# Attention beside paged decode: the value products of a head's last row tile move ahead of the decode scores on TensorE

## The edit

In the steps with g = 3 (`TT` is 4) TensorE makes `row_values(n - 1)`, three products for row tile q = 2 of the head, before `cache_scores(n - 1)`; in the other steps the order stays. No operation is added, removed or resized, and no other engine's program is touched.

```diff
                 if n == 1:
                     pe.wait_ge(s_qpd, 64)
+                if g == TT - 1:
+                    row_values(n - 1)
                 if n >= 1:
                     cache_scores(n - 1)
-                if n >= 1:
+                if n >= 1 and g < TT - 1:
                     row_values(n - 1)
                 if s >= 1 and g == 2:
                     turn_weights(s - 1)
```

## The program it belongs to

```python
def _attend_block(q_lat, q_pe, c_kv, k_pe, q_pos, k_pos):
    s = (jnp.einsum('bqhc,bkc->bhqk', q_lat, c_kv)
         + jnp.einsum('bqhr,bkr->bhqk', q_pe, k_pe)) * ATTN_SCALE
    s = jnp.where(k_pos[None, None, None, :] <= q_pos[None, None, :, None], s, -jnp.inf)
    p = jax.nn.softmax(s, axis=-1)
    return jnp.einsum('bhqk,bkc->bqhc', p, c_kv)
# MLA_H = 8 heads, 8 decode rows, 16 pages of 128 positions for each decode row
```

## The kernel as it stood

| what | before |
| --- | --- |
| median of 3 runs | 1052.84 us (1052.14 to 1054.67) |
| time of the profiled execution | 1053.58 us |
| span of the profiled execution | 1051.8 us |
| TensorE busy over the span | 984.9 us, 94% |
| VectorE, ScalarE, GpSimd busy | 522.1, 354.5, 88.4 us |
| TensorE's share of the chain that ended last | 85% |
| mean granted TensorE clock | 0.974 |
| the loop of 32 steps | 819 to 966 us of the span |
| TensorE busy in 895 to 914 us, about one head of the loop | 18.33 of 19.00 us |
| VectorE and ScalarE busy in the same stretch | 9.61 and 9.14 us |

### Profiler output for the unedited kernel

One profiled execution on the slowest core, in us unless ns is written; L12 is line 12 of the kernel. 1 busy time (PEld: TensorE's weight loads), 2 busy tenths in 40 slices (PEclk: granted clock), 3 DMA queues, 4 the chain that ended last, 5 costly groups with the idle time before them and its releaser, 6 DMA issues.

```text
span 1051.8 us, 23991 instructions
## 1 busy us (share of the span) xinstructions
PE 984.9 (94%) x10507; PEld 707.7 (67%) x10507; DVE 522.1 (50%) x1008; ACT 354.5 (34%) x732; POOL 88.4 (8%) x146
## 2 busy tenths in 40 slices
PE   3889999999999999999898999999899999999996
PEld 1467767776776777777554678887665777766566
DVE  3985455554645555464674544674103545443106
ACT  2232333234233332423311344433222454443102
POOL 0011010111101001110100120000010001000101
PEclk9698999999999999999999999999998999999989
DMA  8602040220404022040352743026252024324002
GB/s 351 272 2 81 2 152 15 84 83 3 165 2 164 4 85 82 13 155 2 118 214 82 284 177 145 0 83 271 94 168 56 39 102 158 145 106 156 1 1 82
DMA packets 20136, 110.33 MB, mean 105 GB/s; under 512 B 7224, under 2 KB 11968, under 8 KB 13888
## 3 DMA queue, kind: packets, MB, share of 16 engines
q1 hardware_dynamic: 14144, 85.18, 21.6%
q0 software_dynamic: 2304, 20.97, 5.4%
q10 hardware_dynamic: 3584, 2.65, 0.8%
HBM read 102.27 MB, written 5.19 MB: 102 GB/s over the span
## 4 chain that ended last, share of the span: by engine, by line
PE 85%; DVE 5%; DMA 3%; ACT 3%; issue 2%; SPq 1%; ACTq 0%; DVEq 0%
PE pj L1040 22%; PE pj L1506 7%; PE pj L1427 6%; PE pj L1592 3%; PE pj L1278 3%; PE pj L1657 3%; PE bk L969 2%; PE bk L1644 2%; DMA XM<-in_ada 2%; PE bk L1572 2%; PE pj L1447 2%; PE bk L1161 2%; PE bk L1151 2%; PE pj L1676 2%; PE bk L1628 2%
## 5 line engine op out<-in xcount | busy, mean ns | idle before, releaser
L1040 PE MATMUL pj<-XM,ring 128*128 128x260 f32 x992 | 256.3, 399 | 2.8 <-DVE R L1955 2.0
L1040 PEld LDWEIGHTS pj<-XM,ring 128*128 128x128 f32 x992 | 178.8, 191 | 41.9 <-issue 11.1
L1506 PE MATMUL pj<-R,ring 128*128 128x256 f32 (+1 forms) x352 | 78.3, 384 | 0.0
L1506 PEld LDWEIGHTS pj<-R,ring 128*128 128x128 f32 x352 | 66.6, 190 | 10.9 <-issue 0.9
L679 ACT ACTIVATE arena<-ring 64x256 f32<-64x256 f32 x80 | 33.2, 415 | 79.1 <-DVE ring L2009 77.8
L2017 DVE TENSOR_TENSOR arena<-arena,bk 128x512 f32<-128x512 f32 x40 | 27.5, 688 | 63.2 <-PE bk L1161 63.1
L1988 DVE TENSOR_TENSOR ring<-bk,arena 128x512 f32<-128x512 f32 x32 | 22.1, 689 | 36.7 <-PE bk L1106 36.2
L910 ACT ACTIVATE arena<-bk,arena 128x128 f32<-128x128 f32 (+3 forms) x32 | 16.9, 528 | 52.4 <-DVE arena L2303 52.4
L2012 DVE TENSOR_TENSOR arena<-bk,arena 128x512 f32<-128x512 f32 x40 | 27.4, 685 | 13.7 <-PE bk L1151 13.7
L1278 PE MATMUL pj<-R,ring 128*128 128x512 f32 x64 | 32.7, 623 | 1.6 <-DMA ring<-in_w_out 1.6
L1427 PE MATMUL pj<-XM,R 128*128 128x384 f32 (+1 forms) x128 | 33.6, 424 | 0.0
(11 more groups left out here) (367 smaller groups left out, 1814.2 us busy)
## 6 DMA issues: line engine op xcount, KB each, us to landing
ring<-in_ada SPq DMA_DIRECT2D x10, 2048.0 KB, 8.3
ring<-in_w_in SPq DMA_DIRECT2D x8, 2048.0 KB, 7.3
XM<-in_ada SPq DMA_DIRECT2D x6, 2048.0 KB, 14.0
ring<-in_b_w_in SPq DMA_DIRECT2D x3, 2048.0 KB, 7.8
ring<-in_w_out SPq DMA_DIRECT2D x2, 2048.0 KB, 8.2
R<-in_xT SPq DMA_DIRECT2D x2, 1040.0 KB, 6.0
R<-in_xT SPq DMA_DIRECT2D x1, 2080.0 KB, 12.4
XM<-in_Sd SPq DMA_DIRECT2D x1, 2048.0 KB, 18.6
```

The source lines that it names most:

```text
L1040: last = mm(out, w[:, e, k, :], XM[:, e, k, a * HALF:(a + 1) * HALF], start=(k == 0), stop=(k == KT - 1))
L1506: last = mm(pj[:, v // 2 % 2, v % 2, 0:c.stop - c.start], w[:, k, e * P:(e + 1) * P], H1[:, k, c], start=(k == 0), stop=(k == KT - 1))
```

## A guess before measuring

The prediction took TensorE to bound the loop, busy 18.33 of every 19.00 us. Eight heads x 0.7 us = 5.6 us, so 1052.84 - 5.6 = 1047.2 us, range 1045.8 to 1050.0.

## Timing with the edit

The changed kernel took 1043.31 us (median of 5 runs, 1041.92 to 1046.97), beside 1052.84 us for the kernel of before (median of 5, 1049.84 to 1054.74).

What follows compares the result with a forecast made beforehand.

Steps and rivals of the forecast that it cites:

- the wait sits in the steps with g = 3: TensorE's decode scores wait there for ScalarE's copy of the turned pages, once a head, 5.8 us in all.
- the products fit the gap: In g = 3 steps, three value products started at about 901.3 us end near the moment the page copy lands.
- the decode scores start no later: In g = 3 steps, they begin at about 902.1 us as before; turning the rows follows at about 902.9, not 903.63.
- The size: In the loop, each head gains 0.65 to 0.75 us; 8 heads x 0.7 us = 5.6 us.
- the 5.8 us of recorded wait: Upper bound on the loop's gain, beside 8 x 0.77 = 6.2 us of moved products.
- nothing takes the gain back: In the loop, half idle ScalarE and VectorE move along with TensorE; no fixed time behind cancels the 5.6 us.
- the softmax chain of the next head's first tile: Strongest way to no gain, with page gathers: following steps held up, 1052.8 us; chance 0.12 for within 0.3%.
- the sum's last step: Whole kernel: the loop's 5.6 us taken from 1052.84 us gives 1047.2 us.

## Looking back

### Why the prediction was right in its mechanism and missed in its time

The main cause of the measured gain is the filled wait: TensorE's list held the decode scores at its head, waiting for ScalarE's copy of the turned pages, 5.8 us over eight heads, while three value products whose inputs were ready stood behind them. With the products ahead, 0.4 us of the wait is left and the loop, from the first start of the decode scores to the last, takes 139.9, 140.0 and 139.9 us in three profiles, in place of 145.7 in both profiles of before.

- That the wait sits in the steps with g = 3, the last of the four that a head has, because the next head's first prompt scores are short, was right: with the same move at g = 2 instead the loop changed by 0.4 us and the time by nothing measurable (ratio 0.9994).
- That the products fit the gap and the decode scores start no later was right: both orders start them 1.05 us after the prompt scores. With the three products cut to one of 8 columns the old order's loop fell by 4.0 us, and the new order's did not change (140.0 us): in the new order they run for nothing.
- The size was right inside the loop: 0.65 to 0.75 us a head was said, 5.6 us in all, and it measured 0.72 a head, 5.8 in all; with the move in four of the eight heads it was 2.9. That this equals the 5.8 us of recorded wait, which the prediction gave as a bound, is partly luck: the last head waited 1.1 us and gave 0.71, with 0.4 us of wait left, and the others gave 0.72 with a recorded wait of 0.67. What was gained is the time that the products had held TensorE, 0.77 us a head, less 0.05.
- That nothing takes the gain back was right: the softmax chain of the next head's first tile moved along with TensorE, and its only waits left in the loop are 0.4 us for this copy and 0.2 us that stood there before.
- What failed is the sum's last step, 1052.84 - 5.6 = 1047.2, with a range of 1045.8 to 1050.0. It put everything outside the loop at no change, without a reason, and the measured 1043.31 us lies under the range. In the traces of before and after 4.2 us of the difference lay before the loop and 1.7 us behind it, in instructions that the change does not touch; the profiled execution of the changed kernel was the fastest of its five. Executions of the unchanged kernel ran from 1049.6 to 1056.7 us, those of the changed one from 1041.9 to 1051.4. Three profiles of the changed kernel reached the loop at 814.8, 815.0 and 822.6 us: for the same instructions TensorE was busy 762.7, 761.9 and 770.6 us there, at a mean granted clock of 0.98, 0.99 and 0.97. Three timings of it lay 8.8, 8.5 and 5.7 us under before in the mean; the one measured first was a lucky one. The second and the third ran on different chips, but the spread is not one between chips: within the third alone six executions ran from 1042.8 us, at a mean granted clock of 0.983, to 1051.4 us, at 0.970.

So of the 9.5 us the loop gave 5.8, and the rest lies outside it, much of it chance. Two other kernels with the same loop lay less far under before in the mean: 6.4 us where the moved products were also cut to one of 8 columns (loop 140.0 us), and 6.0 us where the products at g = 2 went ahead too (139.6 us). All 17 executions of the changed kernel have a mean of 1045.4 us, standard error 0.7, against 1052.8 (59 executions, 0.2) before: 7.4 us. Whether the 1.6 us beyond the loop are more than chance, these runs can't tell: the part behind the loop took 85.4 or 85.5 us in the four whose loop ended first of the ten profiles that were taken of all kernels, and 87.0 or 87.1 us in the other six, so a shorter loop may help there too, but that was not tested by itself.

The Trainium skill, page "PSUM — Partial Sum Buffer", section "Engine vs sequencer instructions", says that TensorE's products start and complete in program order, though a weight load may overlap products under way. The traces agree: in the old order the ready products started only 0.78 us after the decode scores that had waited (902.08 and 902.86 us).

### What to carry to other kernels

Where an in-order engine waits at the head of its list for another engine's copy, look right behind that wait for work whose inputs are already stored; moved ahead it costs nothing as long as it ends before the copy does, and the gain is then about the time that it held the engine before, here 0.72 of 0.77 us a head. In this kernel the wait appeared where the work ahead of it was shortest, and the same move in a step without a gap gave nothing. And before a few microseconds of a whole-kernel time are credited to a change, cut the traces at the first and last instruction that the change reaches: the loop agreed to 0.1 us in three profiles of one kernel while what lay ahead of it differed by 7.8.

### What the runs showed of the hardware that was not expected

The granted clock of TensorE showed one of two levels, 1.00 (as over the whole loop) and 0.50 of full speed (as from 30 to 40 us of the trace of before), that is 2.4 and 1.2 GHz, or a mean of them over a window. The same instructions met it differently from execution to execution: 32 matmul instructions behind a wait of 1.98 us for VectorE took 7.28 us in one profile and 8.97 in another of the same program, and 16 narrow ones (8 columns) near the end 1.95 and 3.59. Single executions of the changed kernel differed by up to 9.4 us (1041.9 us at a mean granted clock of 0.981, 1051.4 us at 0.970), more than the change gave in the loop.

The Trainium skill, page "TensorE: Matmul & The Clock Gate", section "What's actually happening", says that the clock is set by how busy the engine has been recently and that the ratio took two values only in the kernels measured for it. The levels seen agree. The two low stretches shown here came after a wait of 1.98 us and among narrow instructions; that what looks like the same history in the profile can end with a drop or without one is what these runs add.
